# A decoder layer on eight cores: fillers ahead of the token mixers, the fourth tile's second input stream spread out, the last down blocks not stored as bf16

## The diff under test

Side steps: the squares of tile 3's input follow each other without empty slots, then come the rope steps of tile 2, then the root and half of the normalized pieces, the rope steps of tile 3, and the other half, one step in a slot. Of tile 2's first part of the joint pass, the pieces of tile 0's `xn` come earlier. `LEAD` changes its sign: at equal waits the merge and out steps are chosen later, the fillers and other steps sooner; `SEEDS` breaks ties otherwise. `HELD` lets the last four gate-and-up blocks of the second SwiGLU's tile 2 wait for the fourth `out` step of tile 3, and no longer those of two earlier tiles. The squares of that tile's last norm use other buffers, free after tile 3's merge. The down blocks of the second SwiGLU's last part are loaded as f32 for each tile, and not stored in bf16.

```diff
-    for x in [[("gw", 0, 1), ("gw", 1, 1)], *x2[0:4], [("gw", 2, 1)], *x2[4:8], [("xr", 2), ("gw", 3, 1)], n[0][0:4],
+    for x in [[("gw", 0, 1), ("gw", 1, 1)], *x2[0:4], n[0][0:2], [("gw", 2, 1)], *x2[4:8], n[0][2:4], [("xr", 2), ("gw", 3, 1)],
...
-    o += [x for c in range(8) for x in ([x3[c]], [])[:1 + c % 2]]
-    return o + [[x3[8]], x3[9:11], x3[11:13], x3[13:15], x3[15:17]] + rope[2] + rope[3]
+    return o + [[x] for x in x3[0:8]] + rope[2] + [[x] for x in x3[8:13]] + rope[3] + [[x] for x in x3[13:17]]
...
-        return [(kind, 1 if w == "u" else 2, last, i, t)]
+        return [(kind, 1 if w == "u" else 2, last, i, t)] + ([("mz", 3, *MZ_END)] if (w, t) == ("z", 2) else [])
...
-HELD = {("gx", 1, 18, 3): ("out", 0, 7), ("gx", 2, 18, 0): ("out", 1, 7)}
+HELD = {("gx", 2, 18, 2): ("out", 3, 3)}
...
-SEEDS = (0, 116, 287, 221, 0, 618, 530, 19, 0, 987, 0, 0, 0, 150, 445, 0, 0, 815, 0, 0,
-         0, 0, 133, 17, 452, 627, 0, 0, 0, 0, 898, 571, 0, 492, 342, 0, 0, 559, 0, 0)
+SEEDS = (0, 0, 897, 0, 214, 0, 946, 497, 0, 0, 0, 0, 0, 0, 29, 739, 608, 142, 291, 0,
+         259, 227, 159, 0, 0, 678, 0, 799, 621, 0, 171, 446, 734, 0, 0, 0, 379, 599, 924, 0)
...
-LEAD = 0.2
+LEAD = -0.2
...
-        return block[1] == 2 and block[3] == 0
+        return block[1] == 2 and block[3] == 0 or block[:3] == ("dx", 2, len(WIDE) - 1)
...
-    return from_f32(block) and block[0] != "xw"
+    return from_f32(block) and block[0] != "xw" and block[:3] != ("dx", 2, len(WIDE) - 1)
...
+        if (w, t) == ("z", 2):
+            return (X[6][:], X[7][:]), X[3][:], X[3][:]
```

More of the change, by code:

```diff
@@ L771, in copies_of @@
     if k == "dx":
-        return [x for x in LOADS if (x[:2] == ("dn", 1) if block[1] == 1 else x[:2] == ("dx", 2) and x[3] == 0)]
+        return [x for x in LOADS if (x[:2] == ("dn", 1) if block[1] == 1 else x[:2] == ("dx", 2) and x[3] == 0 and kept(x))]
     return [] if k in EARLY else [(k, 0, block[2])]
@@ L1414, in scalar @@
                     act.wait_ge(*after("s", ("mz", t, *MZ_END)))
-                if (w, t) in FILL_NORMS:
+                if (w, t) == ("z", 2):
+                    act.wait_ge(*after("s", ("mz", 3, *MZ_END)))
+                elif (w, t) in FILL_NORMS:
                     act.wait_ge(*after("a", GU_BEFORE[w, t]))
@@ L2158 @@
 AT_POSITION = {s: i for i, s in enumerate(ORDER)}
-GU_BEFORE = {x: max((g for g in GU if AT_POSITION[g] < AT_POSITION["sq", *x, 0]), key=AT_POSITION.get) for x in FILL_NORMS}
+GU_BEFORE = {x: max((g for g in GU if AT_POSITION[g] < AT_POSITION["sq", *x, 0]), key=AT_POSITION.get) for x in FILL_NORMS[:3]}
 NORM_BEFORE = {}
 for _g in GU:
-    _n = [x for x in FILL_NORMS if AT_POSITION["nm", *x, 7] < AT_POSITION[_g]]
+    _n = [x for x in FILL_NORMS[:3] if AT_POSITION["nm", *x, 7] < AT_POSITION[_g]]
     if _n:
```

## The program it belongs to

```python
def reference(x, mem, positions, ...):   # x (8, 2048, 1024), D_FF 2816, DEPTH 1
    h = x
    h = h + 0.5 * _swiglu(_rmsnorm(h, ffn1_norm), ffn1_wg, ffn1_wu, ffn1_wd)
    h = h + _mixer(h, mem, positions, ...)
    h = h + 0.5 * _swiglu(_rmsnorm(h, ffn2_norm), ffn2_wg, ffn2_wu, ffn2_wd)
    return _rmsnorm(h, final_norm)

def _swiglu(x, wg, wu, wd):
    return (jax.nn.silu(x @ wg) * (x @ wu)) @ wd

def _mixer(...):
    z = _rmsnorm(h, mix_norm) @ w_in
    o_mla = latent attention, 8 heads, causal;  o_gla = gated linear attention, 4 heads
    o_x = cross-attention into 256 memory tokens
    gates = sigmoid(gz + gate_bias)
    return (gates[0] * o_mla @ mla_w_o + gates[1] * o_gla @ gla_w_o + gates[2] * o_x @ x_w_o) @ w_out
```

## Baseline

| what | value |
|---|---|
| median of 3 runs | 1719.01 us (1717.12 to 1722.32) |
| profiled execution, time and span | 1717.7 us, 1716.7 us |
| spans of the 8 cores | 1695.8 to 1716.7 us |
| TensorE (PE) busy | 1622.0 us, 94% |
| VectorE (DVE), ScalarE (ACT) busy | 952.8 us, 742.1 us |
| DMA moved | 278.11 MB, mean 162 GB/s |

### Its profile

One profiled execution on the slowest core, in us unless ns is written; L12 is line 12 of the kernel. 1 busy time (PEld: TensorE's weight loads), 2 busy tenths in 40 slices (PEclk: granted clock), 3 DMA queues, 4 the chain that ended last, 5 costly groups with the idle time before them and its releaser, 6 DMA issues.

```text
span 1716.7 us, 25973 instructions; the slowest of 8 cores (1695.8 to 1716.7 us)
## 1 busy us (share of the span) xinstructions
PE 1622.0 (94%) x7648; PEld 737.1 (43%) x7648; DVE 952.8 (56%) x1615; ACT 742.1 (43%) x1189; POOL 101.5 (6%) x185
## 2 busy tenths in 40 slices
PE   6899997999999999999999799999989999997996
PEld 2344543444444444344444244444434444443443
DVE  3666434847756447745545764544585444565445
ACT  4202121135646424855623376564335767642112
POOL 0111110101000000101102000000010000000000
PEclk9999998999999999999999899999999999999999
DMA  9699999986545466799768763344575322364442
GB/s 217 136 151 181 158 165 176 165 165 212 188 112 137 148 151 208 161 221 202 212 192 230 226 200 105 117 134 152 156 255 165 111 84 77 105 196 141 138 145 86
DMA packets 90248, 278.11 MB, mean 162 GB/s; under 512 B 10432, under 2 KB 14784, under 8 KB 89792
## 3 DMA queue, kind: packets, MB, share of 16 engines
q1 hardware_dynamic: 67616, 201.00, 36.6%
q0 software_dynamic: 22496, 75.44, 26.2%
HBM read 273.19 MB, written 69.99 MB: 200 GB/s over the span
## 4 chain that ended last, share of the span: by engine, by line
PE 81%; DMA 9%; DVE 3%; issue 3%; ACT 3%; SPq 0%; DVEq 0%; ACTq 0%; POOLq 0%
PE ps_all L1126 29%; PE ps_all L1099 25%; PE ps_all L1146 9%; PE ps_all L1136 6%; PE ps_all L1234 3%; PE ps_all L1221 3%; DMA X<-x 3%; PE ps_all L1242 2%; DMA hS<-x 1%; DMA ring<-wb 1%; DMA dnb<-ring 1%; DMA gub<-ring 1%; DMA ring<-gub 1%; DMA X<-posr 1%; DVE hS L1604 1%
## 5 line engine op out<-in xcount | busy, mean ns | idle before, releaser
L1126 PE MATMUL ps_all<-nt,ring 128*128 128x512 bf16 x1408 | 319.1, 382 | 6.6 <-DVE nt L1604 3.8
L1099 PE MATMUL ps_all<-nt,ring 128*128 128x512 bf16 x1344 | 316.2, 380 | 4.3 <-DVE X L1601 3.6
L1126 PE MATMUL ps_all<-B,ring 128*128 128x512 bf16 x1280 | 286.8, 383 | 4.3 <-DVE B L1604 4.1
L1604 DVE SCALAR_TENSOR_TENSOR hS<-ps_all,hS 128x512 f32<-128x512 f32 (+1 forms) x280 | 181.6, 672 | 67.1 <-PE ps_all L1146 42.7
L1126 PEld LDWEIGHTS ps_all<-nt,ring 128*128 128x128 bf16 x1408 | 137.9, 98 | 175.1 <-issue 15.7
L1099 PEld LDWEIGHTS ps_all<-nt,ring 128*128 128x128 bf16 x1344 | 131.4, 98 | 162.1 <-issue 6.9
L1126 PEld LDWEIGHTS ps_all<-B,ring 128*128 128x128 bf16 x1280 | 126.0, 99 | 158.5 <-issue 12.4
L1503 ACT ACTIVATE P<-ps_all 128x512 bf16<-128x512 f32 (+1 forms) x288 | 148.5, 575 | 74.3 <-PE ps_all L1221 71.5
L1604 DVE SCALAR_TENSOR_TENSOR F<-F,ps_all 128x512 f32<-128x512 f32 x110 | 75.6, 687 | 178.2 <-ACT F L1397 177.9
L1146 PE MATMUL ps_all<-aF,ring 128*128 128x512 bf16 x704 | 168.0, 381 | 2.8 <-DMA ring<-f2d 1.9
L1604 DVE SCALAR_TENSOR_TENSOR X<-X,ps_all 128x512 f32<-128x512 f32 (+1 forms) x112 | 76.9, 687 | 133.9 <-PE ps_all L1099 112.5
(11 more groups left out here) (213 smaller groups left out, 1606.8 us busy)
## 6 DMA issues: line engine op xcount, KB each, us to landing
ring<-wb SPq DMA_DIRECT2D x104, 512.0 KB, 4.7
ring<-gub SPq DMA_DIRECT2D x88, 512.0 KB, 3.5
gub<-ring SPq DMA_DIRECT2D x44, 512.0 KB, 13.6
ring<-dnb SPq DMA_DIRECT2D x48, 384.0 KB, 3.3
ring<-wb SPq DMA_DIRECT2D x48, 256.0 KB, 3.9
ring<-f1g POOLq DMA_DIRECT2D x22, 512.0 KB, 19.4
ring<-f2g POOLq DMA_DIRECT2D x22, 512.0 KB, 9.1
wb<-wm POOLq DMA_DIRECT2D x20, 512.0 KB, 23.6
```

Source lines behind the costliest of these rows:

```text
L1099: i = e.matmul(out, lhsT=w[:, k, col:col + 128], rhs=source(k), start=k == 0, stop=k == nk - 1)
L1126: i = e.matmul(ps(s, name), lhsT=w[:, o + c, :], rhs=source, start=c == 0, stop=c == 7)
L1604: return e.scalar_tensor_tensor(out=out, in0=in0, scalar=scalar, in1=in1, op0=op0, op1=op1)
```

## Expected

TensorE, busy 94% of the span, was taken as the bound, so reordering could only win back idle time and half-clock stretches. Terms: -13 + 3 - 9 + 4 = -15 us, giving 1704 us, between 1688 and 1722.

## Measured

The edit saved 1.1% of the run time.

The changed kernel took 1704.54 us (median of 5; the profiled execution 1702.5 us, its slowest core 1701.4 us, core 5). The kernel before took 1720.7 us in the same runs (median of 5), and the ratio is 0.9885, 95% interval 0.9858 to 0.9911: 1.15% or about 20 us faster. Forecast were 1704 us and 15 us.

The account below looks back on a forecast made before the run.

Parts of the forecast that it names:

- The first SwiGLU's 13 less 3 us: First SwiGLU, fourth tile's second stream: moved rope steps remove most of VectorE's load wait and TensorE's stop, -13 us, +3 us back.
- the loss of 4 us: Place left open: new weight-block waits from the new order and the last down blocks as f32 through GpSimd's queue, +4 us.
- Four held blocks and their down steps: End of the third mixer's merge: some 20 us of held work fills TensorE's waits of 3.8 and 2.9 us, -9 us.
- the part for the clock: First SwiGLU, behind TensorE's 11.7 us stop: clock at 0.80 in that slice, worth some 5 us more.
- The price: First SwiGLU: squares follow without gaps, so their own loads have four steps in place of six; 3 us given back.
- The other side: Last tile's attention and merge: fillers run too early, each hand-over between engines is exposed, 1730 us; slower overall given 0.17.

## Afterwards

### Why the prediction was right

Forecast were 1704 us and a gain of 15 us; measured were 1704.5 us and a gain of 1.15%, some 20 us. The main cause of the gain is that two long stops of TensorE are gone: VectorE waiting for input loads in the first SwiGLU, with the down sums queued behind it (8.2 us by the side steps put alone into the kernel before: mean span of the cores 1714.5 to 1706.3 us), and the gap between the last tile's merge and its second SwiGLU (8.0 us by the traces: 99.5 to 91.5 us for the same 400 matmuls; and 13.5 us of mean span were lost when the held fillers were taken out of it again). A third, smaller one at the start (3.5 us) was not forecast. Both mechanisms that the forecast names are the ones that the runs show. That its 1704 us came out to the microsecond is luck: against the mean of the kernel before the gain was some 5 us larger than its sum. The first SwiGLU's 13 less 3 us measured 8.2, the start's 3.5 us were missing, and the loss of 4 us that it counted elsewhere is not shown.

- **"VectorE waits for the second stream, TensorE behind it; worth 13 us, less 3 us for the closer squares."** The mechanism was right. With the changed order of the first SwiGLU alone (start and side steps), the kernel took 0.9931 of the time before, interval 0.9903 to 0.9959, and the wait of 11.7 us was gone. The 13 us fit the core they were read from, though the part for the clock was set too high: its 100 matmuls took 35.2 us before and 21.6 us after, 13.6 us, of which 11.7 us were the stop and 1.9 us the lower clock behind it (nine matmuls 427 ns apart in place of 216 ns), not some 5 us: 0.20 of a 25 us window is 5 us, but for most of the time at the lower clock TensorE stood still. Over the 8 cores of that execution the same matmuls took 21.6 to 35.9 us before, so the loss was 8.5 us in the mean and nothing on two cores, and 21.6 us on all of them after. The forecast took the slowest core's loss for all. The price was rightly placed but not rightly sized: ScalarE waited 7.6 us for the first stream in place of 0.9 us, and TensorE did not feel it: its only wait from 200 to 310 us was 2.0 us for a down block. What did come was another price, a late f32 down block of up to 7.1 us, some 3 us in the mean of the cores (65.2 to 67.9 us for 300 matmuls); why it comes late is open.

- **Not in the forecast: the start.** Four normalized pieces of tile 0 were moved ahead. TensorE's wait for tile 2's first piece fell from 2.94 to 0.28 us, and the first 200 matmuls took 72.1 us in place of 76.1. With the side steps changed but the start as before, the mean span was 3.5 us longer than with both. The diff had the line and the forecast passed it over.

- **"Four held blocks and their down steps fill the end of the last merge; 9 us."** Right: 8 us less in the traces. With those 12 steps moved just ahead of the out steps, the changed kernel took 12 us more (0.9956 of the time before in place of 0.9885), with waits of 7.11 and 3.80 us and the clock at 0.73 around them. The 4 us above the 8 belong to the new order, which puts all squares behind the out steps: it can afford this only because fillers stand there.

- **"The new order and the f32 blocks lose 4 us somewhere."** No such loss is shown. The f32 blocks cost nothing that shows: stored in bf16 again, the kernel took 0.9889 in place of 0.9885. The 8.7 us wait for a weight block went away, and other waits for weight blocks came (4.1 and 3.6 us on the profiled core). From the 1700th to the 6700th matmul the new order took 1081.9, 1080.7 and 1081.0 us in three traces, against 1078.3 us in the one of the kernel before, 3 to 4 us more; but the old order, with the first SwiGLU changed in whole or in part, took 1083.7 and 1082.7 us. With the fillers taken out of the last gap, which leaves the changed first stage and the rest of the new order, the kernel stands 3.1 us behind the changed first stage alone (mean spans 1705.9 and 1702.8 us), about what its longer gap costs (103.0 us in place of 99.5 for 400 matmuls). So the rest of the new order, earlier fillers and other tie-breaks taken together, is worth nothing that shows here; it pays only through the block that is held back for the end. The sign of `LEAD` was not changed by itself.

- **"The other side: the last tile's attention and merge stand without fillers, 1730 us."** It did not come. From 1500 to 1600 us TensorE was busy 96.2%, against 91.0% before.

The stretches of the two profiled executions add up to 13.2 us, while the executions as a whole show 20 to 22 us. The one profiled execution of the kernel before was itself short: its 8 cores averaged 1707.4 us, all its executions 1714.5 us. Its three cores with the longest stop behind the loads (34.9 to 35.9 us for the 100 matmuls) had spans of 1712.9 to 1716.7 us, like the other executions, and the two without it 1695.8 and 1699.3 us. So in the others the load wait was probably long on most cores, and the 13 us nearer the truth than the mean of 8.5; but none of the others has a trace, and this stays open.

The Trainium skill (DMA: Bandwidth & Descriptors, section Issuing engines are not separate DMA queues) says that transfers issued from SyncE and GpSimd run on the same 16 engines and interleave. The trace is in line with it: SyncE's 256 KB input loads took 21.3 us to land while SyncE's stores and GpSimd's f32 blocks ran beside them and the engines were at 0.94 to 1.05 of the time (200 to 300 us). Spreading the loads did not make them faster (20.2 us); it moved their consumers.

### What to carry to other kernels

Where an engine works in order, a load that it waits for stops everything queued behind it, so look at what stands behind the wait and not only at who waits: 15.7 us of waits on VectorE, ahead of down sums, cost TensorE 11.7 us, and 7.6 us on ScalarE, ahead of work with slack, cost it nothing. Before sizing such a wait from one core and one execution, read it on all cores and see whether the execution is a usual one. And a few blocks of independent work kept back for the one hand-over that has no other filler were worth 8 us against the order before, and 12 us within the new order, while the rest of the new order was worth nothing that shows.

When two orders are compared stretch by stretch, a stretch must hold the same waits in both. TensorE's wait for one weight block lies ahead of the 1768th matmul before and behind it after, on the profiled cores as long:

```profile
428.25 1.04 PE L1242 MATMUL ps_all<-ring,nt 128*128 128x512 bf16 x4 [3.28 <-DMA ring<-wb]
```

```profile
437.03 1.57 PE L1243 MATMUL ps_all<-ring,nt 128*128 128x512 bf16 x4 [3.30 <-DMA ring<-wb]
```

Cut there, the new order seems to win 4.4 us ahead of the cut (19.6 to 15.2 us from the 1700th matmul) and to lose 8.0 us behind it (1058.7 to 1066.7 us up to the 6700th); in one piece the difference is 3.6 us.

### What was not expected of the hardware

The same program on eight cores of one chip stood 0 to 14 us at the same place (21.6 to 35.9 us for the same 100 matmuls), in one execution, when it waited for loads in a stretch with the DMA engines at 0.94 and more; at the gap that no load is part of, the waits were 2.9 and 3.8 us on all eight cores alike. And the half clock behind a long stop cost less than the granted clock of a 25 us window suggests: 1.9 us behind a stop of 11.7 us (window at 0.80) and 0.9 us behind stops of 7.11 and 3.80 us (window at 0.73), because most of the time at the lower clock TensorE stood still or waited for VectorE's pieces.
